# A gated DeltaNet layer with chunks of 64 tokens in place of 128

### Which function is being tuned?

```python
def gated_delta_chunked(q, k, v, g, beta, s0):
    c = min(T, CHUNK)                      # CHUNK = 64
    n = T // c
    gc = jnp.cumsum(g, axis=-1)            # within a chunk
    decay = jnp.exp(jnp.where(causal, gc[..., :, None] - gc[..., None, :], -jnp.inf))
    kk = jnp.einsum('nbhid,nbhjd->nbhij', k, k)
    a_low = jnp.where(strict, beta[..., :, None] * kk * decay, 0.0)
    lhs = a_low + jnp.eye(c, dtype=a_low.dtype)
    rhs = jnp.concatenate([v * beta[..., None], k * (beta * jnp.exp(gc))[..., None]], axis=-1)
    sol = lax.linalg.triangular_solve(lhs, rhs, left_side=True, lower=True)
    u, wk = sol[..., :dv], sol[..., dv:]
    qk = jnp.where(causal, jnp.einsum('nbhid,nbhjd->nbhij', q, k) * decay, 0.0)
    q_dec = q * jnp.exp(gc)[..., None]
    k_dec = k * jnp.exp(gc[..., -1:] - gc)[..., None]
    g_last = jnp.exp(gc[..., -1])

    def step(s, xs):
        u_c, w_c, qk_c, qd_c, kd_c, gl_c = xs
        v_new = u_c - w_c @ s
        o_c = qd_c @ s + qk_c @ v_new
        s = s * gl_c[..., None, None] + kd_c.T @ v_new
        return s, o_c
```

### What was edited?

The prompt's chunks become 64 tokens long, as the reference has them, and a tile of 128 tokens now holds two chunks. The mask of the prompt becomes one of 64-token blocks, and the prompt's inverse takes six levels instead of seven; the sample's takes five as before. The recurrence has 64 steps for the prompt instead of 32. The first product of such a step has 64 columns of weights and writes partitions 0 to 63 or 64 to 127; the products of the query with the state and of the new values with the scores move 64 columns; the state's product still takes the whole tile of keys, with the other half of the new values held at zero by a memset and by separate buffers for even and odd chunks. The vector of decays at chunk ends grows from 5 to 9 entries for each head.

```diff
-CHUNK = 128
+CHUNK = 64
 CHUNKS = TP // CHUNK
-LEVELS, SAMPLE_LEVELS = 7, 5
+LEVELS = 6
...
-        v_new = cut("c r n", c=2, r=2, n=P)
+        v_new = cut("c r n", c=3, r=2, n=P)
...
         def levels_of(q):
-            return LEVELS if q < NH else SAMPLE_LEVELS
+            return LEVELS if q < NH else LEVELS - 1
...
             def recur_v(n):
-                m, r, state = (TS, TS * (h % 4), state_s) if c == "s" else (CHUNK, 0, state_p)
+                m, r, state = (TS, TS * (h % 4), state_s) if c == "s" else (CHUNK, CHUNK * (c % 2), state_p)
                 t = slice(TP, T) if c == "s" else slice(CHUNK * c, CHUNK * (c + 1))
                 pe.matmul(psum[r:r + m, n % 2, 0:P], w_neg[:, h, t], state[:, h, :], start=True, stop=True,
                           tile_position=(0, r)).then_inc(v_made, 1)
...
             def recur_os(n):
                 if c == "s":
                     k = slice(r, r + m)
-                    qk, kd, v, at = qk_s[k, h // 4, k], kdec_s[k, h // 4, :], v_new[k, 1, n % 2, :], (r, 0)
+                    qk, kd, v, at = qk_s[k, h // 4, k], kdec_s[k, h // 4, :], v_new[k, 2, n % 2, :], (r, 0)
                 else:
-                    qk, kd, v, at = qk_t[:, h, t], gz[:, GZ_K + h, t], v_new[:, 0, n % 2, :], (0, 0)
+                    qk, kd, v, at = qk_t[:, h, t], gz[:, GZ_K + h, c // 2 * P:(c // 2 + 1) * P], v_new[:, c % 2, n % 2, :], (0, 0)
                 pe.matmul(psum[:, 2 + n % 2, 0:m], state[:, h, :], gz[:, GZ_Q + h, t], start=True, stop=False)
                 pe.matmul(psum[:, 2 + n % 2, 0:m], v, qk, start=False, stop=True, tile_position=at)\
                     .then_inc(o_made, 1)
                 pe.matmul(psum[:, 4 + n % 2, 0:P], kd, v, start=True, stop=True, tile_position=at)\
...
             def columns():
                 dve.wait_ge(rows_exp, 1)
+                dve.memset(v_new, 0.0)
...
             def recur_v(n):
-                m, r = (TS, TS * (h % 4)) if c == "s" else (CHUNK, 0)
-                src = u_s[r:r + m, h // 4, :] if c == "s" else gz[:, GZ_V + h, c * P:(c + 1) * P]
-                dve.tensor_tensor(v_new[r:r + m, 1 if c == "s" else 0, n % 2, :], psum[r:r + m, n % 2, 0:P], src, ALU.add)\
+                m, r = (TS, TS * (h % 4)) if c == "s" else (CHUNK, CHUNK * (c % 2))
+                src = u_s[r:r + m, h // 4, :] if c == "s" else gz[r:r + m, GZ_V + h, c // 2 * P:(c // 2 + 1) * P]
+                dve.tensor_tensor(v_new[r:r + m, 2 if c == "s" else c % 2, n % 2, :], psum[r:r + m, n % 2, 0:P], src, ALU.add)\
                     .then_inc(v_new_ready, 1)
```

### Where does the old version spend its time?

How to read it: one execution, slowest core, us unless ns; L and a number is a source line. 1 busy time by engine, 2 the same in 40 slices (tenths; PEclk the granted TensorE clock), 3 DMA queues, 4 the chain that set the end, 5 groups by cost and what they waited for, 6 DMA issues and landing times.

```text
span 3886.0 us, 63127 instructions
## 1 busy us (share of the span) xinstructions
PE 3616.0 (93%) x26442; PEld 3392.7 (87%) x26442; DVE 1985.5 (51%) x2159; ACT 579.6 (15%) x1133; POOL 2198.0 (57%) x956
## 2 busy tenths in 40 slices
PE   6999999899999799999979999989979988999997
PEld 3999999789567799999979999988978877999997
DVE  5735637538633665373654434356756655332334
ACT  2000000321222300000030000024222233000001
POOL 3767767456001577686757767765630005777775
PEclk9999999899789899999989999999989988999998
DMA  5333323142100233242323323321230001222221
GB/s 204 143 109 108 135 94 130 69 101 105 65 22 12 87 116 125 93 150 100 108 71 107 112 91 111 111 82 55 76 68 1 1 12 55 87 87 87 86 86 66
DMA packets 80752, 342.81 MB, mean 88 GB/s; under 512 B 13961, under 2 KB 17545, under 8 KB 50937
## 3 DMA queue, kind: packets, MB, share of 16 engines
q1 hardware_dynamic: 36976, 248.02, 18.0%
q10 hardware_dynamic: 43656, 93.11, 7.5%
HBM read 329.99 MB, written 11.11 MB: 88 GB/s over the span
## 4 chain that ended last, share of the span: by engine, by line
PE 74%; issue 12%; POOL 6%; DVE 5%; ACT 2%; ACTq 1%; POOLq 0%; DVEq 0%
PE psum L578 62%; POOL w_lo L494 3%; POOL w_hi L491 2%; PE psum L562 2%; PE psum L943 1%; DVE arena L1532 1%; PE psum L955 1%; PE psum L958 1%; PE psum L600 1%; ACTq L1141 1%; PE psum L545 1%; PE psum L616 1%; DVE hid_hi L1606 0%; PE psum L904 0%; DVE arena L1853 0%
## 5 line engine op out<-in xcount | busy, mean ns | idle before, releaser
L491 POOL TENSOR_TENSOR w_hi<-raw,one_col 128x1024 fp32r<-128x1024 f32 x464 | 935.2, 2016 | 1602.2 <-PE psum L578 806.5
L578 PE MATMUL psum<-h_hi,w_hi 128*128 128x272 f32 x5120 | 1488.6, 291 | 21.8 <-POOL w_lo L494 16.0
L578 PE MATMUL psum<-h_hi,w_lo 128*128 128x272 f32 x5120 | 1480.9, 289 | 0.0
L578 PE MATMUL psum<-h_lo,w_hi 128*128 128x272 f32 x5120 | 1479.2, 289 | 0.0
L494 POOL TENSOR_TENSOR w_lo<-raw,w_hi 128x1024 fp32r<-128x1024 f32 x464 | 1221.7, 2633 | 36.4
L578 PEld LDWEIGHTS psum<-h_hi,w_hi 128*128 128x128 f32 x5120 | 965.5, 189 | 43.1 <-issue 42.0
L578 PEld LDWEIGHTS psum<-h_lo,w_hi 128*128 128x128 f32 x5120 | 965.0, 188 | 0.2 <-issue 0.2
L578 PEld LDWEIGHTS psum<-h_hi,w_lo 128*128 128x128 f32 x5120 | 964.6, 188 | 0.0
L578 PE MATMUL psum<-hid_hi,w_hi 128*128 128x272 f32 x2048 | 606.8, 296 | 0.6
L578 PE MATMUL psum<-hid_hi,w_lo 128*128 128x272 f32 x2048 | 599.7, 293 | 0.0
L578 PE MATMUL psum<-hid_lo,w_hi 128*128 128x272 f32 x2048 | 599.1, 293 | 0.0
(11 more groups left out here) (283 smaller groups left out, 3179.8 us busy)
## 6 DMA issues: line engine op xcount, KB each, us to landing
raw<-in_w_stream SPq DMA_DIRECT2D x232, 1024.0 KB, 4.8
arena<-in_ada_w ACTq DMA_DIRECT2D x72, 768.0 KB, 5.6
arena<-in_ada_w ACTq DMA_DIRECT2D x32, 384.0 KB, 4.3
spare<-in_ada_w ACTq DMA_DIRECT2D x5, 768.0 KB, 16.9
rel_spread<-arena ACTq DMA_DIRECT2D x1, 3072.0 KB
spare_h<-in_ada_w ACTq DMA_DIRECT2D x3, 768.0 KB, 15.6
x<-in_x_t SPq DMA_DIRECT2D x1, 2176.0 KB, 18.5
out_y_t<-x SPq DMA_DIRECT2D x1, 2176.0 KB, 7.0
```

The lines of the kernel that those rows point to most:

```text
L491: pool.tensor_tensor(w_hi[:, u], raw[:, s, u], one_col[:].broadcast_to([P, D]), ALU.mult)\
L578: mm = pe.matmul(psum[:, 2 * u + b, 0:HT], a[:, u, w], m[:, k, t], start=(k == 0 and i == 0), stop=(k == KD - 1 and i == 2))
```

### How long did it take before?

| | |
|---|---|
| median time of 3 | 3887.82 us (3878.95 to 3888.15) |
| profiled execution | 3887.82 us, span 3886.0 us |
| TensorE busy in the span | 3616.0 us (93%) |
| VectorE, ScalarE, GpSimd busy | 1985.5, 579.6, 2198.0 us |
| chain that ended last | TensorE 74%, issue 12%, GpSimd 6%, VectorE 5% |

### What was predicted before the run?

TensorE's chain of waits was taken to fill the DeltaNet inversion and recurrence. From 3887.8 us, less 22.3 (inversion), plus 37.4 (recurrence) and 0.5 (memset), came 3903 us, range 3884 to 3932.

### Did it help?

Slower: a run takes 2.2% more time than it did.

The changed kernel takes 3967.23 us (median of 4) against 3884.11 us (median of 4), about 83 us more; the ratio, taken over all executions, is 1.0218, with a 95% interval of 1.0204 to 1.0230. The kernel before takes 3878 to 3881 us in most executions and about 3888 us in the others, of which the profiled one is; over the 17 executions taken beside the experiments its median is 3879.12 us, and the experiments' ratios are taken against those.

A forecast was written before the change was run, and what follows sets the result against it.

The forecast's parts named there:

- the sum: Whole kernel: 3887.8 us before, less 22.3 in the inversion, plus 37.4 in the recurrence and 0.5 for one memset: 3903 us.
- A stay at the half clock: Recurrence: half of the new prompt steps at the half clock would add some 30 us more, outside the summed time.
- The cost of a step: Recurrence: a new prompt step taken at 1.03 us, the old at 0.89; 64 against 32 steps add 37.4 us.
- The upper bound: Recurrence: 1.14 us a prompt step, from the sample step's 2.28 us at clock 0.50; the kernel would take 3910 us.
- a narrow first product delays weight loads: Recurrence: the sample's narrow first product loads weights 0.22 us late; two shape switches per new step should cost part of that.
- half the moving columns save little: Recurrence: two of four products moving 64 columns, not 128, bring little, since sample steps moving 32 are not shorter.
- the case that these products run in half the time: Recurrence, strongest way to faster (0.08): shape switches free, 0.67 us a step, 64 steps 42.9 us, kernel 3880 us.
- The gain in the inversion: Inversion: one level of 5.58 us fewer for each of four pairs of heads, 22.3 us off the end.
- The memset: One added memset: under 1 us, entered as 0.5 us.

### Why was the prediction wrong?

The prediction was 3903 us, between 3884 and 3932; the kernel took 3967.23 us, 83 us above the kernel before where 15 had been forecast. The sign was right, the size was not.

- **Main cause: TensorE's granted clock stayed at 0.50 through all 64 prompt steps of the recurrence.** Before, the prompt steps also began at 0.50, left so by the sample's steps, and rose to 1.00 within some 10 us. With the narrow steps a step took 2.20 us to the end. With wide steps for the first 32 and the narrow ones for the last 32, the same narrow steps ran at 1.00 and took 1.23 us, and the kernel 3903.06 us. With the changed kernel's query and score products widened to 128 moving columns, the clock rose and the recurrence took 97.7 us (3108.1 to 3205.8) instead of 155.6, also with 1.23 us a step at 1.00. The difference, 57.9 us, is the price of the clock, more than half of the 105.8 us that the recurrence grew by. The Trainium skill, in "TensorE: Matmul & The Clock Gate", section "What's actually happening", says that "the default state is throttled, and activity releases the throttle". The trace agrees in part: the clock stood at 0.50 and rose to 1.00 in the full-width steps of the kernel before, but in the narrow steps of the changed one TensorE was recorded busy for 50.00 of 50.00 us and was still granted 0.50.
- **The step that failed: the sum took the granted clock of the old prompt steps, 1.00, for the new ones.** A stay at the half clock was put at 30 us, for half of the steps, beside the sum, so that with it the time came out at the range's upper end; the stay lasted through all 64 steps and cost 57.9 us. The sign to read was in the profile before: the sample's narrow steps ran at 0.50 with TensorE busy for 11.40 of 11.40 us, and only with the full-width steps behind them did the clock rise.
- **The cost of a step was also mis-sized at full clock.** It was put at 1.03 us, between 0.89 and 1.14; it is 1.23 us. The upper bound came from halving the sample step's 2.28 us at 0.50. The trace of the kernel before has a sample step at 1.00 as well, and it took 1.31 us (3129.37 to 3130.68), not 1.14; first products, and the window's granted clock in the third number from the end:

```profile
3129.37 0.41 PE L983 MATMUL psum<-arena,spare 128*32 128x128 f32 x2 [0.44 <-DVE arena L2013]
3130.68 0.64 PE L983 MATMUL psum<-arena,spare 128*32 128x128 f32 x2
...
3127.00:3130.70 3.70, 2.73 (x21) 1.91 (x21) 0.56 (x2) 1.09 (x5) 0.00 (x0) 1.00 0.00 0
```

So the sample's step does not halve when the clock doubles. The 0.20 us that were missing make 12.8 us over 64 steps. Of a narrow prompt step, the switches cost 0.50 us at 0.50 (2.20 less the 1.70 of a step with all weights at full width) and still 0.34 us at 1.00 (1.23 less 0.89). With the query and score products widened the recurrence took 21.3 us more than with everything widened (97.7 against 76.4 us), which is about the switches' share.
- **That a narrow first product delays weight loads was right.** In the changed kernel its own load waits 0.22 us and the next one, of full width, 0.33 us. Widening the first product alone brought the idle time of these loads in the prompt steps from 34.4 to 1.2 us and the kernel to 3891.5 us. The Trainium skill, in "TensorEngine Tiling (Array Packing)", section "Key Properties", says "Mode switching requires drain"; the trace agrees with these gaps.
- **That half the moving columns save little was right.** With all weights at full width and 64 moving columns in two of four products a step took 0.92 us at 1.00, not the 0.67 that the prediction gave for the case that these products run in half the time: the weight loads follow each other at 0.22 us for either width. The ground given for it did not show this, as the length of the sample's steps also holds late loads, of 0.22 us and 0.38 us at 0.50:

```profile
3138.08 0.50 PEld L1001 LDWEIGHTS psum<-arena 128*128 128x128 f32 x2 [0.38 <-DVE arena L2013]
```

- **The gain in the inversion was nearly right:** 19.9 us of the 22.3 forecast. In one pair of heads of the changed kernel the clock fell for a moment (0.72 between 2950 and 2956 us), and its first level took 1.6 us longer than in the kernel before.
- **The memset** took 0.70 us, under the 1 us forecast.

In all, the 105.8 us that the recurrence grew by are 26.6 for twice the prompt steps (with all four products wide the recurrence took 76.4 us against 49.8), 21.3 for the switches of shape and 57.9 for the clock. Even the first of these is more than the inversion gave back: with all products wide the kernel took 3886.41 us, 0.2% above the kernel before, whose median was 3879.12 us beside it.

What stays open is what exactly the chip watches when it releases the clock. Widening the first product's weights or the moving columns did it alone; the sample's steps and the narrow prompt steps did not. With only the moving columns widened, a step at 0.50 still took 2.20 us with the same late loads, and the clock rose: so neither the switches of shape nor the step's length held it by themselves. Open too is what brings the clock down: the sample's steps of the kernel before were entered at 1.00 and ran at 0.50 from about 3130.7 us on, and no run tells whether their narrow products did that or the idle time at their start (TensorE busy for 2.73 of the 3.70 us before).

### What carries over to other kernels?

Ask of a stretch at which granted clock it is entered and whether the new instructions would raise it: cutting the width of products can keep a stretch at the half clock (2.20 us a step here, against 1.23 at full clock), with the engine shown as busy throughout. Halving a chunk doubles the steps of the recurrence, and here a step did not shrink with its moving columns while its weights stayed 128x128 (0.92 us against 0.89); weigh this against the inversion's one level. Where a narrow product stands among wide ones, giving it the full tile and using half of its output is worth a try: here it brought 3967.23 us down to 3891.5.

### What did the runs show of the hardware that was not expected?

- The same narrow prompt steps ran at 0.50 for some 140 us when entered at 0.50, and at 1.00 for 38 us when entered at 1.00. The clock of these steps depended on what ran ahead of them.
- The switches of shape in a step cost 0.34 us at 1.00 and 0.50 us at 0.50, while the step without them went from 1.70 to 0.89 us: they do not halve with the clock, and weigh more at full speed.
- A weight load that started late at a switch of shape is shown as released by VectorE's addition, or by "issue". The idle time went away with the switch (34.4 us down to 1.2) while the addition stayed as it was.
